# A two-block transformer on one core: the first norm's token factor moved behind the first projection

## The diff under test

The projection now takes the input times its channel gain, without the token factor: ScalarE writes the high part of each chunk directly from `h` with the gain as its scale, and VectorE the low part (all 16 of them; GpSimd has none). The input is loaded in parts of 2, 2, 4 and 8 chunks with weight units between. The squares of the first token tile come after these splits, its sums inside job 2, its spread at the end of job 2, and the sums of the second token tile inside job 4. The token factor is multiplied in on VectorE when a bank is emptied (`value`), into one of two slots in SBUF from which ScalarE takes the high and VectorE the low part. Five banks are used in place of four. The eight filler tiles of the attention stage get the same extra multiplication.

```diff
@@ -583,31 +583,39 @@
         pT1 = [(sb(f"pT1H{i}", [TN], RX + (20 + 4 * i) * KB, F32R)[:], sb(f"pT1L{i}", [TN], RX + (22 + 4 * i) * KB, F32R)[:])
                for i in range(2)]
         bias_loaded = sem("bias_loaded")
-        ctx0 = sb("ctx0", [4, 2 * CTX], A_R + 112 * KB)
+        ctx0 = sb("ctx0", [4, 2 * CTX], A_R + 24 * KB)
         ctx_loaded, ctx_step = sem("ctx_loaded"), sem("ctx_step")
 
 
         par_loaded, vz1_zero = sem("par_loaded"), sem("vz1_zero")
         x_loaded = [sem(f"x_loaded{i}") for i in range(4)]
-        x_squares = Squares("x_squares", TILES1, A_R + 96 * KB)
-        norm1 = Norm("norm1", lambda c, ti: h[:, c, TN * ti:TN * ti + TN], TILES1,
-                     lambda c, ti: pcol("attn_norm", c), None,
-                     lambda part, c, ti: (uL if part else uH)[:, c, TN * ti:TN * ti + TN], A_R + 140 * KB,
-                     x_ready=lambda eng, c, ti: eng.wait_ge(x_loaded[2 * ti + c // 4], 16),
-                     squares=x_squares)
+        x_squares = Squares("x_squares", TILES1, A_R + 112 * KB)
+
+
+        X_PARTS = [(0, 0, 2), (0, 2, 4), (0, 4, 8), (1, 0, 8)]
+
+        def x_ready(eng, c, ti):
+            part = [i for i, (t_, lo, hi) in enumerate(X_PARTS) if t_ == ti and lo <= c < hi][0]
+            eng.wait_ge(x_loaded[part], 16)
+
+        norm1 = Norm("norm1", lambda c, ti: h[:, c, TN * ti:TN * ti + TN], TILES1, None, None, None, A_R + 150 * KB,
+                     x_ready=x_ready, squares=x_squares, scaled=True, values=lambda c, ti: None)
+        x_hi, x_lo, qkv_lo = norm_sems["hi_ready"], norm_sems["ready"], norm_sems["ready_pool"]
+        norm_counts["hi_ready"] += 2 * KC
+        norm_counts["ready_pool"] += 10 + 8
+        qkv_v = [sb("qkv_v0", [TN], A_R + 188 * KB), sb("qkv_v1", [TN], A_R + 154 * KB)]
         consts_set, qkv_done, qkv_hi, qkv_drained = (sem("consts_set"), sem("qkv_done"), sem("qkv_hi"),
                                                       sem("qkv_drained"))
         def qkv_sp(sp):
-            for part, loaded in enumerate(x_loaded):
-                ti, c = part // 2, part % 2 * 4
-                sp.dma_start(h[:, c:c + 4, TN * ti:TN * ti + TN], t["x"][:, c:c + 4, TN * ti:TN * ti + TN])\
-                    .then_inc(loaded, 16)
-                if part == 1:
-                    load_unit(sp, 0)
-                    load_unit(sp, 1)
-            for u in range(2, 8):
+            for part, (ti, lo, hi) in enumerate(X_PARTS):
+                sp.dma_start(h[:, lo:hi, TN * ti:TN * ti + TN], t["x"][:, lo:hi, TN * ti:TN * ti + TN]).then_inc(x_loaded[part], 16)
+                if part < 3:
+                    load_unit(sp, part)
+            for u in range(3, 8):
                 load_unit(sp, u)
-                if u == 3:
+                if u == 4:
+                    norm1.wait_ready(sp, 2 * KC)
+                    sp.wait_ge(squares_added, x_squares.added0 + x_squares.FREE + 2 * KC)
                     sp.dma_start(ctx0[:].rearrange("p a f -> p (a f)").rearrange("p (c f) -> p c f", c=KC), t["ctx"])\
                         .then_inc(ctx_loaded, 16)
 
@@ -618,16 +626,30 @@
             pool.wait_ge(consts_set, 3)
             pool.memset(vz1H[:, :, 64:P].bitcast(F32), 0.0).then_inc(vz1_zero, 1)
             pool.memset(vz1L[:, :, 64:P].bitcast(F32), 0.0).then_inc(vz1_zero, 1)
-            norm1.pool(pool)
 
         QKV_JOBS = [(0, 0), (1, 0), (2, 0), (0, 1), (1, 1), (2, 1)] + [(v, ti) for v in range(3, 6) for ti in range(2)]
+        QKV_BANKS = 5
+        QKV_SPLIT = [j for j, (v, ti) in enumerate(QKV_JOBS) if v != 1]
 
         def qkv_bank(j):
-            return bank(j % 4)
+            return bank(j % QKV_BANKS)
 
         def qkv_split(j):
 
             return {4: 3, 5: 4, 7: 5, 9: 6, 11: 7}.get(j, UNITS)
+
+        def qkv_slot(j):
+            return qkv_v[QKV_SPLIT.index(j) % 2][:]
+
+        def x_high(act, c, ti):
+            norm1.x_ready(act, c, ti)
+            act.activation(uH[:, c, TN * ti:TN * ti + TN], norm1.x(c, ti), ACT.Copy, scale=pcol("attn_norm", c)).then_inc(x_hi, 1)
+
+        def x_low(dve, c, ti):
+            dve.wait_ge(x_hi, KC * ti + c + 1)
+            w = slice(TN * ti, TN * ti + TN)
+            dve.scalar_tensor_tensor(uL[:, c, w], norm1.x(c, ti), pcol("attn_norm", c), uH[:, c, w].bitcast(F32), ALU.mult,
+                                     ALU.subtract).then_inc(x_lo, 1)
 
         def qkv_act(act):
             act.dma_start(par[:], t["par"]).then_inc(par_loaded, 16)
@@ -636,29 +658,40 @@
             act.dma_start(cds[:], t["cds"]).then_inc(bias_loaded, 16)
             act.wait_ge(consts_set, 3)
             act.activation(rms_cols[:, 2, 0:1], eps[:, 0:1], ACT.Sqrt)
+            act.wait_ge(par_loaded, 32)
+            for c in range(KC):
+                x_high(act, c, 0)
+                if c in (1, 3):
+                    split_hi(act, c // 2)
             for c in range(KC):
                 norm1.act_square(act, 0, c)
-            split_hi(act, 0)
-            split_hi(act, 1)
+                if c == 5:
+                    split_hi(act, 2)
+            for c in range(KC):
+                x_high(act, c, 1)
             norm1.act_root(act, 0)
-            for c in range(KC):
-                norm1.act_high(act, c)
+            for c in range(2):
                 norm1.act_square(act, 1, c)
-            split_hi(act, 2)
-            norm1.act_root(act, 1)
+
+            def factor(ti):
+                norm1.wait(act, "spread", ti + 1)
+                act.copy(norm1.rs[:, ti, :], bank(norm1.sum_banks[ti])).then_inc(norm_sems["rstd_ready"], 1)
 
             def high(j):
                 v, ti = QKV_JOBS[j]
                 if v != 1:
                     H = kH[:, TN * ti:TN * ti + TN] if v == 0 else aH[:, v - 2, TN * ti:TN * ti + TN]
-                    act.wait_ge(qkv_done, j + 1)
-                    act.copy(H, qkv_bank(j)).then_inc(qkv_hi, 1)
-
-            for c in range(KC):
-                norm1.act_high(act, KC + c)
-                if c == 3:
+                    act.wait_ge(qkv_drained, j + 1)
+                    act.copy(H, qkv_slot(j)).then_inc(qkv_hi, 1)
+
+            factor(0)
+            for c in range(2, KC):
+                norm1.act_square(act, 1, c)
+                if c == 4:
                     high(0)
+            norm1.act_root(act, 1)
             high(2)
+            factor(1)
             act.wait_ge(bias_loaded, 16 * 2)
             norm1.wait_ready(act, 2 * KC)
             act.dma_start(bias8[:], t["bias8"]).then_inc(bias_loaded, 16)
@@ -666,58 +699,67 @@
             for j in range(3, 12):
                 high(j)
                 split_hi(act, qkv_split(j))
-                if j == 6:
+                if j == 7:
                     act.wait_ge(ctx_loaded, 16)
                     act.activation(ctx0[:], ctx0[:], ACT.Square).then_inc(ctx_step, 1)
 
         def qkv_dve(dve):
             x_squares.start(dve)
+            dve.wait_ge(par_loaded, 32)
+            dve.wait_ge(consts_set, 3)
+            for c in range(KC):
+                x_low(dve, c, 0)
+                if c in (1, 3):
+                    split_lo(dve, c // 2)
             for c in range(KC):
                 x_squares.dve(dve, c, c % 2, 0, TN)
-            split_lo(dve, 0)
-            dve.wait_ge(par_loaded, 32)
-            dve.wait_ge(consts_set, 3)
+                if c == 5:
+                    split_lo(dve, 2)
             norm1.dve_root(dve, 0)
-            split_lo(dve, 1)
             for c in range(KC):
-                norm1.dve_value(dve, c)
-                if c:
-                    norm1.dve_low(dve, c - 1)
-                    x_squares.dve(dve, KC + c - 1, (c - 1) % 2, 1, TN)
-            norm1.dve_low(dve, KC - 1)
-            x_squares.dve(dve, 2 * KC - 1, 1, 1, TN)
-            split_lo(dve, 2)
-            norm1.dve_root(dve, 1)
-            highs = [0]
+                x_low(dve, c, 1)
+
+            def value(j):
+                v, ti = QKV_JOBS[j]
+                dst = vT[:, TN * ti:TN * ti + TN] if v == 1 else qkv_slot(j)
+                dve.wait_ge(qkv_done, j + 1)
+                norm1.wait(dve, "rstd_ready", ti + 1)
+                if v != 1 and QKV_SPLIT.index(j) >= 2:
+                    dve.wait_ge(qkv_lo, QKV_SPLIT.index(j) - 1)
+                dve.tensor_tensor(dst, qkv_bank(j), norm1.rs[:, ti, :], ALU.mult).then_inc(qkv_drained, 1)
 
             def low(j):
                 v, ti = QKV_JOBS[j]
                 if v == 1:
-                    dve.wait_ge(qkv_done, j + 1)
-                    dve.tensor_copy(vT[:, TN * ti:TN * ti + TN], qkv_bank(j)).then_inc(qkv_drained, 1)
                     return
                 H, L = (kH, kL) if v == 0 else (aH[:, v - 2], aL[:, v - 2])
                 H, L = H[:, TN * ti:TN * ti + TN], L[:, TN * ti:TN * ti + TN]
-                highs[0] += 1
-                dve.wait_ge(qkv_hi, highs[0])
-                dve.tensor_tensor(L, qkv_bank(j), H.bitcast(F32), ALU.subtract).then_inc(qkv_drained, 1)
```

(67 more changed lines are left out.)

## The program it belongs to

```python
def rms_norm(x, g):
    y = xf * lax.rsqrt(jnp.mean(xf * xf, axis=-1, keepdims=True) + RMS_EPS)
    return (y * g).astype(x.dtype)

u = rms_norm(h, attn_norm[i])     # h: 1024 tokens x 1024 channels
qkv = u @ w_qkv                   # 1024 x 1280: 16 query heads, 2 key, 2 value heads of 64
q, k, v = jnp.split(qkv, ...)
s = q . k * HD ** -0.5            # inside a window of 128, ALiBi bias, sinks, softmax
o = probs . v
h = h + o @ w_o
```

## Baseline

| what | measured |
|---|---|
| profiled span | 2032.5 us |
| median of the runs | 2036.62 us |
| TensorE matmuls busy | 1964.3 us, 97% |
| VectorE busy | 1466.7 us, 72% |
| ScalarE busy | 898.4 us, 44% |
| GpSimd busy | 323.5 us, 16% |
| TensorE on the chain that ended last | 85% |
| VectorE split of one weight unit (L173), mean of one | 1.243 us |
| DMA in the first 20 us | 308 GB/s |
| TensorE busy in the first 20 us | 3.91 us |
| TensorE busy from 20 to 40 us | 17.49 us |
| TensorE sums and spread of the second token tile | 1.05 us at 34.75 us, 1.12 us at 37.28 us |

### One profiled run, no edit

How to read it: one execution, slowest core, us unless ns; L and a number is a source line. 1 busy time by engine, 2 the same in 40 slices (tenths; PEclk the granted TensorE clock), 3 DMA queues, 4 the chain that set the end, 5 groups by cost and what they waited for, 6 DMA issues and landing times.

```text
span 2032.5 us, 26674 instructions
## 1 busy us (share of the span) xinstructions
PE 1964.3 (97%) x9870; PEld 1615.6 (79%) x9870; DVE 1466.7 (72%) x2527; ACT 898.4 (44%) x1719; POOL 323.5 (16%) x273
## 2 busy tenths in 40 slices
PE   6999999999999999999979999999999999999997
PEld 4877787888888788877768888788877877888785
DVE  7368877688888988878879896685364366777744
ACT  5265554655556444323522242652243235555522
POOL 2034432333431000000200010000020012222200
PEclk9999999999999999999989999999999999999998
DMA  3285951455565444544131156234122211101212
GB/s 123 103 224 170 243 151 42 166 196 177 192 211 191 155 161 141 169 148 125 52 124 42 39 144 167 71 114 160 36 114 73 73 47 40 40 27 42 109 52 93
DMA packets 78944, 241.36 MB, mean 119 GB/s; under 512 B 9312, under 2 KB 22240, under 8 KB 74848
## 3 DMA queue, kind: packets, MB, share of 16 engines
q1 hardware_dynamic: 72096, 192.12, 28.5%
q0 software_dynamic: 4272, 38.75, 7.8%
q10 hardware_dynamic: 2448, 8.79, 1.1%
HBM read 195.63 MB, written 68.16 MB: 130 GB/s over the span
## 4 chain that ended last, share of the span: by engine, by line
PE 85%; DVE 8%; ACT 3%; issue 2%; DMA 2%; POOL 1%; SPq 0%; DVEq 0%; ACTq 0%; POOLq 0%
PE banks L178 25%; PE banks L179 25%; PE banks L180 25%; PE banks L918 3%; PE banks L901 3%; PE banks L934 1%; ACT logits L1111 1%; PE banks L936 1%; DVE wL L173 1%; PE banks L357 1%; DMA raw<-in_wstream 1%; DVE mod_junk L2104 1%; DVE logits L987 1%; DVE x_squares_acc L240 1%; DVE xo L3331 0%
## 5 line engine op out<-in xcount | busy, mean ns | idle before, releaser
L178 PE MATMUL banks<-u2H,wH 128*128 128x512 f32 (+1 forms) x704 | 261.2, 371 | 16.4 <-DVE wL L173 11.9
L179 PE MATMUL banks<-u2L,wH 128*128 128x512 f32 (+1 forms) x704 | 257.0, 365 | 0.0
L180 PE MATMUL banks<-u2H,wL 128*128 128x512 f32 (+1 forms) x704 | 256.8, 365 | 0.0
L173 DVE TENSOR_TENSOR wL<-raw,wH 128x1024 fp32r<-128x1024 f32 x101 | 125.6, 1243 | 73.2 <-ACT wH L168 73.0
L178 PEld LDWEIGHTS banks<-u2H,wH 128*128 128x128 f32 x704 | 133.9, 190 | 39.7 <-DVE wL L173 12.6
L1142 POOL TENSOR_SCALAR logits<-logits,stat 128x256 f32<-128x256 f32 (+3 forms) x96 | 121.6, 1312 | 263.8 <-DVE stat L1017 263.7
L2472 DVE SCALAR_TENSOR_TENSOR conv_out<-conv_in,par,conv_out 128x1295 f32<-128x1295 f32 x108 | 162.6, 1562 | 0.6
L180 PEld LDWEIGHTS banks<-u2H,wL 128*128 128x128 f32 x704 | 133.6, 190 | 21.5
L179 PEld LDWEIGHTS banks<-u2L,wH 128*128 128x128 f32 x704 | 133.9, 190 | 20.1 <-issue 0.2
L168 ACT CAST wH<-raw 128x1024 fp32r<-128x1024 f32 x101 | 105.8, 1048 | 81.3 <-DMA raw<-in_wstream 79.3
L178 PE MATMUL banks<-kpH,formH 128*128 128x512 f32 x336 | 132.4, 394 | 4.2 <-DVE hm L2124 3.5
(11 more groups left out here) (420 smaller groups left out, 5142.8 us busy)
## 6 DMA issues: line engine op xcount, KB each, us to landing
raw<-in_wstream SPq DMA_DIRECT2D x101, 512.0 KB, 3.6
mod_w<-in_mod_w SPq DMA_DIRECT2D x48, 512.0 KB, 4.1
hidden_scratch<-hid SPq DMA_DIRECT2D x64, 256.0 KB, 3.4
sraw<-in_sstream SPq DMA_DIRECT2D x28, 512.0 KB, 5.9
sums_scratch<-in_sblocks POOLq DMA_DIRECT2D x12, 1024.0 KB, 11.8
kpR<-hidden_scratch SPq DMA_DIRECT2D x24, 512.0 KB, 5.2
formR<-sums_scratch SPq DMA_DIRECT2D x28, 256.0 KB, 2.7
side_sum<-side_tap POOLq DMA_DIRECT2D x11, 647.5 KB, 5.7
```

The costliest lines, as they stand in the source:

```text
L173: eng.tensor_tensor(wL[:, u % R, :], raw[:, u % R, :], wH[:, u % R, :].bitcast(F32), ALU.subtract)\
L178: first = pe.matmul(out, aH, bH, start=start, stop=False, skip_group_check=more)
L179: pe.matmul(out, aH, bL, start=False, stop=False, skip_group_check=more)
L180: return first, pe.matmul(out, aL, bH, start=False, stop=stop, skip_group_check=more)
```

## A guess before measuring

The prediction took TensorE's start, and whether it is kept fed, as what the change acts through. From 2036.6 us it took 3 to 4 us, less a small later loss, giving 2033.8 us, range 2028.5 to 2038.5.

## Measured

New time over old: 1.0052, so slower.

The changed kernel takes 2045.38 us (median of 4 runs, 2045.03 to 2049.41) against 2036.76 us before (2033.75 to 2037.03): 1.0052 times the time before, 95% interval 1.0038 to 1.0067. By that ratio it is 10.6 us slower; the medians differ by 8.6 us and the two profiled spans by 10.7 us.

A forecast was written before the change was run, and what follows sets the result against it.

The forecast's parts named there:

- TensorE's dense work starts at about 12 us: First stage: dense matmuls begin at about 12 us, before at 21.86 us; first two jobs end some 12 us earlier.
- VectorE ends the second tile's adds near 45 us: Before the sums inside job 4: VectorE, about 29 us busy, ends near 45 us; TensorE, there near 39, waits some 6.
- the slow pace: After TensorE's wait in job 4: matmuls may start 0.42 us apart for a dozen, losing 2.4 us of the gain.
- Three microseconds are gained: End of job 4 in the first stage: near 52 us against about 55 us before, 3 us gained.
- The last job emptied in three steps: End of the projection: three emptying steps instead of two, 0.7 us more before the scores.
- Attention gets eight more VectorE operations: Attention stage: 5.5 us more VectorE work, where VectorE is busy 33.42 of 40 us; most should fit its slack.
- Strongest way to the other side: First stage and attention: TensorE waits 9 us, slow pace follows, added VectorE work delays attention 3 us more; 2039.5 us.
- The sum: Whole kernel: 2036.6 less 3 to 4 us, less a small loss later where the clock holds, giving 2033.8 us.

## Review

### Why the prediction was wrong

The forecast was 2033.8 us, 3 us less than before; the kernel takes 2045.38 us, 8.6 us more by the medians and 1.0052 times the time before by the comparison. **The main cause is the new order of releases in the attention stage, which costs about 10 us.** The change was described as one of the start, but it reaches into that stage: eight tiles of the projection are computed there as filler. Before, TensorE's last matmul released ScalarE's copy of such a tile straight from its bank. Now VectorE multiplies by the token factor first, and ScalarE's copy waits for that. VectorE's multiplication stands behind its normalizing, its logits and its low parts; ScalarE comes to the copy up to 4.3 us sooner and stands, 15.5 us in five waits between 132 and 196 us, and its exponentials and casts, on which TensorE's next products depend, start late. TensorE stood 8.8 of those 64 us, where it stood 0.4 before. Putting this one piece into the kernel before made it 10.2 us slower (1.0050, interval 1.0035 to 1.0065); taking it out of the changed kernel, with the token factor left out of these tiles, gave 1.0007 (0.9998 to 1.0017). Both directions agree with the whole change's 1.0052.

The Trainium skill, in "PSUM — Partial Sum Buffer", section "Engine vs sequencer instructions", says that the queues of ScalarE, VectorE and GpSimd "are strict FIFO". The trace agrees: with ScalarE standing 4.26 us at one copy, none of the operations behind it ran, though they didn't use that tile.

Point by point:

- *TensorE's dense work starts at about 12 us instead of 21.86, and the first two jobs end some 12 us earlier.* Right: 12.91 us, and the two jobs end at 25.1 us instead of 37.3.
- *VectorE ends the second tile's adds near 45 us, TensorE is there near 39 us and waits some 6 us.* Right in kind, too long in size: TensorE was there at 38.5 us and ran the sums at 41.94 us, after 3.42 us of waiting.
- *After the wait TensorE may run a dozen matmuls at the slow pace, 2.4 us.* The pace came back for fewer: about eight starts 0.43 us apart (44.69, 45.12), some 1.6 us by 0.2 us each, granted clock 0.83 between 40 and 50 us.
- *Three microseconds are gained when the fifth job (job 4) ends, less the slow pace.* 5.2 us were (50.4 against 55.6 us), and the same 5.2 us at the end of the projection's last matmul (90.36 against 95.58 us).
- *The last job emptied in three steps (multiply, copy, subtract) costs 0.7 us before the scores.* Undersized. It came to a stop of 2.98 us and then a slow stretch, in which another 1.6 us of the lead went, so that 0.70 us was left at attention's first exponentials. The low part stood behind a weight split that waited 1.63 us for ScalarE; with the low part put first, the stop was 0.90 us.
- *Attention gets eight more VectorE operations, 5.5 us, and most fit in its slack.* This is the step that failed: the term was put at almost nothing, and it cost 10 us. The sentence on the load is true: the same eight operations with ScalarE released by TensorE cost 0.7 us by the medians (2036.39 against 2035.72 us on one chip). I priced the operations and never asked what now waits for them. The diff showed it in one line, `act.wait_ge(qkv_done, ...)` turned into `act.wait_ge(qkv_drained, ...)`.
- *Strongest way to the other side: a longer wait in the first stage and 3 us lost in attention, 2039.5 us.* The right side, but with a cost by load. In the trace the eight attention steps that carry filler tiles (of 16) lose 10.8 us: they gain 1.8 us up to the fourth and lose 12.6 us from there to the eighth, with VectorE less busy (45.56 of 64 us) than before (52.06).
- *The sum: 2036.6 less 3 to 4 us.* It isn't what the terms give. With 3 us gained, 2.4 us for the slow pace and 0.7 us before the scores, the forecast would have been about 2036.7 us, no change; the two costs were named and then left out.

Moving ScalarE's copy about one slot later, behind the multiplication, kept the whole change and brought 2037.59 us, 1.0013 (1.0003 to 1.0022). What is left there lies partly at the last filler tile, whose three steps the next scores wait for (3.12 us ahead before it, 0.46 us behind after it in its one trace); no run tests that place by itself.

The 9 us by which the first stage starts earlier are worth nothing measurable in any run. In the traces they are used up in turn by whatever VectorE does last: the second tile's squares (3.4 us and the slow pace), or, with the sums moved one job later, the split of a weight unit (4.8 us and the slow pace), then the last low part (3.0 us). Some of the lead inside attention isn't theirs: the kernel before with the new emptying alone gains 1.8 us in the first four steps too. With the sums one job later and the last low part first, the median went from 2037.59 to 2037.12 us, where the kernel before measured 2034.63 and 2035.13 us beside them. Open: the chain that would have to be shortened as a whole to keep the head start; only single stops were tried. Open too is how far single runs spread: the kernel with the later copy took 2033.36 to 2039.84 us in ten runs, the kernel before 2031.29 to 2036.54, and the profile of the one with the later copy was taken of its fastest run.

### What to carry to other kernels

When a diff turns a wait on one engine into a wait on another, find where the releasing operation stands in *its* engine's program and compare that with where the waiting one stands; that gap, and not the duration of the added operation, is what to price, since all that stands behind the waiting operation can be late by it. If the operation must be added, try the waiting instruction a slot later in its program: here that gave back 7 to 8 of 10 us. A head start of one engine is worth only what the others' work up to the next meeting point allows, and a stop that is removed can show the next one. And when a forecast is added up, check that each cost named on the way is in the sum.

### What the runs showed of the hardware

TensorE lost its full granted clock after the stops of three to five microseconds between its first product and the first scores, and each of them cost more than itself. After 3.42 us of standing and the sums, it was 0.83 between 40 and 50 us. After 2.98 us, with 12 short score matmuls behind it, it was 0.83 again between 90 and 100 us, and the first matmuls of consecutive products (line 178) started 1.28 us apart (96.12, 97.40) instead of 0.68 us. After 4.81 us, in the kernel with the sums one job later, starts were 0.43 us apart for about 5 us, and the granted clock between 50 and 60 us was 0.69. After 0.90 us, with the last low part first, the clock stayed at 1.00. The length of a stop doesn't decide it alone: in the changed kernel's attention the clock stayed at 1.00 after a stop of 2.38 us (TensorE starts again at 157.04 us), and after one of 2.39 us (at 186.38 us) it was 0.71 over the next 2 us and 0.50 over the 2 us behind those. The two levels are 1.2 and 2.4 GHz; the shares are means over both. At the start of the program the share doesn't show the slow pace: from 12.91 to 16.50 us the matmuls start 0.43 us apart, and the profile gives 1.00 there.

The groups of instructions show the multiplication of a 128 x 512 float32 tile out of a bank at 680 ns on VectorE, whether it was by a constant (the kernel before with the new emptying) or by a constant and a second tile (the kernel with the extra operations).
